# Where float32 weights are cast to bfloat16 over the first six passes, and when a reused row slot is refilled, in a hybrid encoder layer

### Which function is being tuned?

```
h = x
h = h + 0.5 * swiglu(rms_norm(h, ffn1_norm), ffn1_w_gate, ffn1_w_up, ffn1_w_down)
u = rms_norm(h, mix_norm) @ w_in
a = window_attention(q, k, v, sink)
p = multiscale_pool(pc, pool_w, pool_scale)
h = h + concatenate([a, p]) @ w_out
h = h + 0.5 * swiglu(rms_norm(h, ffn2_norm), ffn2_w_gate, ffn2_w_up, ffn2_w_down)
return rms_norm(h, final_norm)
```

### What was edited?

It consists of four parts.

1. Casts spread. Passes 0, 1 and 2 load every chunk with a cast from float32, pass 3 its second half (gate/up chunks 11 to 21, WD blocks 2 and 3), pass 4 all but gate/up chunks 0 to 5 and WD block 0. Layer 0's bfloat16 copies are stored half in pass 1 (chunks 0 to 10, WD blocks 0, 1) and half in pass 3, as steps of their own (`keep_gu`, `keep_wd`), asked for two chunks before TensorE reaches the slot. Layer 1's recasts move from pass 1 to pass 3 (6 chunks and 1 block) and pass 5 (16 and 3), one chunk or more apart, and no recast waits for another.
2. `load_h` of a reused slot is placed at x + 12 instead of x + 3.
3. The first four casts wait for the first four row tiles (`h_first`).
4. In pass 0 the first WD block, the constants, the row tiles 5 to 8 and their norms are placed later; WOUT and the final gain move to pass 1, the latter with its own semaphore.

The core of the diff:

```diff
+def gu_cast_load(s, c):
+    return s in (0, 1, 2) or (s == 3 and c >= 11) or (s == 4 and c >= 6)
+def wd_cast_load(s, b):
+    return s in (0, 1, 2) or (s == 3 and b >= 2) or (s == 4 and b >= 1)
+def gu_keep(s, c):
+    return (s == 1 and c < 11) or (s == 3 and c >= 11)
+def wd_keep(s, b):
+    return (s == 1 and b < 2) or (s == 3 and b >= 2)
+RECAST = {3: [("gu", c) for c in range(6)] + [("wd", 0)],
+          5: [("gu", c) for c in range(6, NCH)] + [("wd", b) for b in range(1, 4)]}
...
                 places.append((x + 0.1, ("load_gu", s * NCH + u[2] + 4)))
+                for kept_s, kept_c in [divmod(s * NCH + u[2] + 2, NCH)]:
+                    if gu_keep(kept_s, kept_c):
+                        places.append((x + 0.2, ("keep_gu", kept_s * NCH + kept_c)))
...
-                    places.append((x + 3, ("load_h", t + HS)))
+                    places.append((x + 12, ("load_h", t + HS)))
         if s == 0:
-            places.append((2.5, ("load_wd", 0)))
-            places += [(4.0 + 14 * k, ("load_const", k)) for k in range(5)]
-            places += [(3.5 + k, ("load_h", 5 + k)) for k in range(4)]
+            places += [(8.2, ("load_wd", 0)), (60.2, ("load_const", 0)), (84.2, ("load_const", 3)), (96.2, ("load_const", 1))]
         if s == 1:
-            for k in range(26):
-                c = k * 17 // 26
-                places.append((fills.index(("up", s, c, 0)) + 0.2 + 0.01 * k, ("recast", k, c)))
+            places += [(0.6, ("load_const", 2)), (30.2, ("load_const", 4))]
+        for k, what in enumerate(RECAST.get(s, [])):
+            c = k * 20 // len(RECAST[s])
+            places.append((fills.index(("up", s, c, 0)) + 0.2 + 0.01 * k, ("recast", what, s, c)))
...
-                if kind == "load_gu" and s[1] < NCH:
+                if kind == "load_gu" and s[1] < NPASS * NCH and gu_cast_load(*divmod(s[1], NCH)):
                     n = s[1]
-                    if n >= 4:
+                    ps, c = divmod(n, NCH)
+                    if n < 4:
+                        e.wait_ge(h_first[n], 16)
+                    else:
                         e.wait_ge(*full(*last_up(n - 4)))
-                        e.wait_ge(gu_kept[n % 4], 16 * (n // 4))
-                    e.dma_start(out=WGU[:, n % 4, :], in_=wgu_d[0][n]).then_inc(gu_cast[n % 4], 16)
+                        if gu_keep(*divmod(n - 4, NCH)):
+                            e.wait_ge(*gu_stored(n - 4))
+                    e.dma_start(out=WGU[:, n % 4, :], in_=wgu_d[PASSES[ps][0]][c]).then_inc(gu_cast[n % 4], 16)
...
+                    if (ps, c) == (4, 0):
+                        e.wait_ge(recast, 16 * len(RECAST[3]))
+                    if (ps, c) == (6, 0):
+                        e.wait_ge(recast, 16 * (len(RECAST[3]) + len(RECAST[5])))
```

More of the change, by code:

```diff
@@ L161, in order @@
                 places.append((x + 0.1, ("load_gu", s * NCH + u[2] + 4)))
+                for kept_s, kept_c in [divmod(s * NCH + u[2] + 2, NCH)]:
+                    if gu_keep(kept_s, kept_c):
+                        places.append((x + 0.2, ("keep_gu", kept_s * NCH + kept_c)))
+                for kept_b in range(4):
+                    if u[2] == BLOCKS[kept_b][3] and wd_keep(s, kept_b):
+                        places.append((x + 0.3, ("keep_wd", s * 4 + kept_b)))
             if u[0] == "down" and u[3] == pass_tiles(u[1])[-1] and u[4] == 1:
@@ L188, in order @@
         if nxt is not None and PASSES[nxt][0] == 0:
-            room = len(fills) - 8.0
             new = pass_tiles(nxt)
+            first = 40.0 if s == 0 else 6.0
+            room = len(fills) - 8.0 - first
             for i, t in enumerate(new):
-                x = 6.0 + (room - 6.0) * i / len(new)
+                x = first + room * i / len(new)
                 if nxt > 1:
                     places.append((max(0.0, x - 6.0), ("load_xs", t)))
+                else:
+                    places.append((x - 16.0, ("load_h", t)))
                 places += norm_steps(t, 0, x)
@@ L328, in build_program @@
         wd_cast, wd_in, wd_kept = sem("wd_cast"), sem("wd_in"), sem("wd_kept")
-        gu_recast = [sem(f"gu_recast{i}") for i in range(2)]
-        wd_recast = sem("wd_recast")
-        mask_in = sem("mask_in")
+        recast = sem("recast")
+        mask_in, gain_in = sem("mask_in"), sem("gain_in")
         id_in, small_in, tables_in, win_in, wout_in, pool_in = [
@@ L765, in pool_program @@
                 elif kind == "recast":
[L766 to L775 removed]
+                    _, (what, k), ps, c = s
+                    e.wait_ge(*full(*last_up(gu_number(ps, c))))
+                    if what == "gu":
+                        e.dma_start(out=wgu_b[1][k], in_=wgu_d[1][k]).then_inc(recast, 16)
+                    else:
+                        rs = slice(BLOCKS[k][0] * 128, (BLOCKS[k][-1] + 1) * 128)
+                        e.dma_start(out=wd_b[1][rs, :], in_=wd_d[1][rs, :]).then_inc(recast, 16)
                 elif kind == "rstd":
@@ new lines, in sync_program @@
+                    e.dma_start(out=WGU[:, n % 4, :], in_=wgu_b[PASSES[ps][0]][c]).then_inc(gu_in[n % 4], 16)
+                elif kind == "load_wd" and s[1] < 4 * NPASS and not wd_cast_load(*divmod(s[1], 4)):
+                    n = s[1]
+                    ps, blk = divmod(n, 4)
+                    rs = slice(BLOCKS[blk][0] * 128, (BLOCKS[blk][-1] + 1) * 128)
+                    e.wait_ge(*full(*last_down(n - 1)))
+                    if wd_keep(*divmod(n - 1, 4)):
+                        e.wait_ge(*wd_stored(n - 1))
+                    if PASSES[ps][0] == 0 and ps <= 5:
+                        e.wait_ge(*wd_stored((1 if blk < 2 else 3) * 4 + blk))
+                    e.dma_start(out=WD[:, 0:len(BLOCKS[blk]), :],
+                                in_=wd_b[PASSES[ps][0]][rs, :].rearrange("(c p) n -> p c n", p=128)).then_inc(wd_in, 16)
+                elif kind == "keep_gu":
+                    n = s[1]
+                    e.wait_ge(*gu_ready(n))
+                    e.dma_start(out=wgu_b[0][n % NCH], in_=WGU[:, n % 4, :]).then_inc(gu_kept[n % 4], 16)
+                elif kind == "keep_wd":
+                    n = s[1]
+                    chunks = BLOCKS[n % 4]
+                    e.wait_ge(*wd_ready(n))
+                    e.dma_start(out=wd_b[0][chunks[0] * 128:(chunks[-1] + 1) * 128, :].rearrange("(c p) n -> p c n", p=128),
+                                in_=WD[:, 0:len(chunks), :]).then_inc(wd_kept, 16)
@@ L848, in sync_program @@
                     e.dma_start(out=SIN[:], in_=sin_d).then_inc(tables_in, 16)
-                    e.dma_start(out=GFIN[:], in_=gfin_d).then_inc(tables_in, 16)
+                elif kind == "load_const" and s[1] == 4:
+                    e.dma_start(out=GFIN[:], in_=gfin_d).then_inc(gain_in, 16)
         block = E(nc.Block())
```

75 lines of the change are left out of this document (26 added, 49 removed).

### What does the profiler show before the change?

One profiled execution on the slowest core, in us unless ns is written; L12 is line 12 of the kernel. 1 busy time (PEld: TensorE's weight loads), 2 busy tenths in 40 slices (PEclk: granted clock), 3 DMA queues, 4 the chain that ended last, 5 costly groups with the idle time before them and its releaser, 6 DMA issues.

```text
span 2619.3 us, 39272 instructions; the slowest of 8 cores (2587.4 to 2619.3 us)
## 1 busy us (share of the span) xinstructions
PE 2337.9 (89%) x12708; PEld 1133.9 (43%) x12708; DVE 1380.9 (53%) x2381; ACT 805.9 (31%) x1541; POOL 185.5 (7%) x401
## 2 busy tenths in 40 slices
PE   4668688797999979999899979999899988999995
PEld 3434243343444434444444434444344434544442
DVE  2324355355664557544665546655575446657543
ACT  2111234112442234312443124422343124434311
POOL 2100000001000010000100010000100000000100
PEclk8878799998999989999999989999899999999998
DMA  9988879644325432354324443254423543333442
GB/s 196 199 175 187 145 139 129 186 154 165 105 89 177 152 138 93 117 163 167 129 93 148 151 165 103 92 170 152 145 96 116 165 156 129 113 105 115 135 152 81
DMA packets 120052, 366.03 MB, mean 140 GB/s; under 512 B 9584, under 2 KB 10096, under 8 KB 119280
## 3 DMA queue, kind: packets, MB, share of 16 engines
q1 hardware_dynamic: 98352, 280.28, 33.1%
q0 software_dynamic: 21504, 83.24, 16.0%
HBM read 369.64 MB, written 51.38 MB: 161 GB/s over the span
## 4 chain that ended last, share of the span: by engine, by line
PE 73%; DMA 14%; DVE 4%; issue 4%; POOL 2%; ACT 2%; another core or an unknown queue 0%; SPq 0%; DVEq 0%; POOLq 0%; ACTq 0%
PE ps L430 40%; PE ps L442 19%; PE ps L465 5%; PE ps L551 4%; DMA out<-H 3%; DMA wgu2b<-wgu 3%; DMA WGU<-wgu 3%; DMA WGU<-wgu1b 2%; PE ps L499 2%; PE ps L453 1%; DMA H<-x 1%; DMA wgu1b<-WGU 1%; DVE H L731 1%; POOL RS L782 1%; PE ps L487 1%
## 5 line engine op out<-in xcount | busy, mean ns | idle before, releaser
L430 PE MATMUL ps<-XNT,WGU 128*128 128x512 bf16 (+2 forms) x5984 | 1314.6, 376 | 82.8 <-DMA WGU<-wgu1b 42.1
L430 PEld LDWEIGHTS ps<-XNT,WGU 128*128 128x128 bf16 x5984 | 585.5, 100 | 713.8 <-issue 154.4
L442 PE MATMUL ps<-WD,HID 128*128 128x512 bf16 x2816 | 650.4, 381 | 1.2 <-DVE HID L648 1.2
L565 ACT ACTIVATE TH<-ps 128x512 f32<-128x512 f32 (+1 forms) x374 | 213.1, 570 | 1077.0 <-PE ps L430 1076.8
L643 DVE SCALAR_TENSOR_TENSOR SG<-TH,ps 128x512 bf16<-128x512 f32 (+1 forms) x374 | 244.7, 654 | 527.1 <-ACT TH L565 526.0
L660 DVE SCALAR_TENSOR_TENSOR H<-ps,H 128x512 f32<-128x512 f32 x512 | 349.7, 689 | 207.3 <-PE ps L442 207.0
L442 PEld LDWEIGHTS ps<-WD,HID 128*128 128x128 bf16 x2816 | 267.0, 98 | 317.3 <-issue 23.5
L648 DVE TENSOR_TENSOR HID<-ps,SG 128x512 bf16<-128x512 f32 (+1 forms) x374 | 247.0, 660 | 179.6 <-PE ps L430 162.3
L610 ACT ACTIVATE P<-SC,NM 128x385 bf16<-128x385 f32 (+1 forms) x256 | 154.1, 604 | 207.1 <-DVE NM L705 206.4
L465 PE MATMUL ps<-WIN,XNTB 128*128 128x288 bf16 (+2 forms) x768 | 153.6, 344 | 15.4 <-DVE XNTB L665 15.4
L779 POOL TENSOR_SCALAR SS<-SS 128x1 f32<-128x1 f32 x128 | 29.9, 234 | 1920.4 <-ACT JUNK L572 1918.2
(11 more groups left out here) (56 smaller groups left out, 964.3 us busy)
## 6 DMA issues: line engine op xcount, KB each, us to landing
WGU<-wgu2b SPq DMA_DIRECT2D x176, 512.0 KB, 3.6
WGU<-wgu1b SPq DMA_DIRECT2D x154, 512.0 KB, 3.5
WD<-wd2b SPq DMA_DIRECT2D x16, 1536.0 KB, 7.5
WD<-wd1b SPq DMA_DIRECT2D x14, 1536.0 KB, 8.6
WD<-wd2b SPq DMA_DIRECT2D x16, 1280.0 KB, 6.5
WD<-wd1b SPq DMA_DIRECT2D x14, 1280.0 KB, 6.8
out<-H POOLq DMA_DIRECT2D x32, 512.0 KB, 3.3
H<-x POOLq DMA_DIRECT2D x27, 512.0 KB, 4.6
```

The lines of the kernel that those rows point to most:

```text
L430: i = e.matmul(out=PS[bank(*s)][:, 0:nn], lhsT=w[:, 0 if kind == "gate" else 1, k, :], rhs=XNT[ps % 2][:, k, o:o + nn], start=(k == 0), st ...
L442: i = e.matmul(out=PS[bank(*s)][:], lhsT=HID[:, hid_slot(ps, c), li * 128:(li + 1) * 128], rhs=WD[:, ci, nh * 512:(nh + 1) * 512], start=( ...
L565: e.activation(out=TH[:, k % 2, 0:nn], in_=PS[bank(*s)][:, 0:nn], func=AF.Tanh, scale=0.5).then_inc(tanh_done, 1)
```

### What were the times without the change?

| what | value |
|---|---|
| median of the runs | 2617.3 us (lowest 2616.66) |
| the profiled execution, its own time | 2620.8 us |
| its span, slowest core | 2619.3 us |
| spans of the eight cores | 2587.4 to 2619.3 us |
| granted clock of TensorE, mean of each core | 0.953 to 0.958 |
| TensorE, matmuls busy | 2337.9 us, 89% |
| VectorE, ScalarE, POOL busy | 53%, 31%, 7% |
| memory read and written by the core | 369.64 MB, 51.38 MB |

### Faster or slower?

The edit saved 4.6% of the run time.

The changed kernel takes 2491.6 us, median of four runs (2488.2 to 2510.2), beside 2616.7 of the kernel before in the same job. The ratio of the means is 0.954, with a 95% interval of 0.948 to 0.960. It is faster by 125 us, where 174 were forecast; 2491.6 lies within the range of 2380 to 2515. The profiled execution took 2494.0 us, its span, on core 7, is 2492.5. Executions in which a die stood at a lower clock are left out, and the experiments told without an interval rest on one undisturbed execution each. Rows of an experiment are of its slowest core.

A forecast was written before the change was run, and what follows sets the result against it. Taken as bounds: TensorE in passes without attention, DMA and POOL's waits at copies, recasts and stores elsewhere. -116 by pass 7, -15.4 in passes 7, 9 and 11 each, -11.5 in 13: -174 from 2617.3, 2443 us; range 2380 to 2515.

The forecast's parts named there:

- Covered: In pass 1, 158 us of DMA hides beside 181 of TensorE, 2 us for the first load; saving 133 by pass 2.
- The slower rival: POOL stands at copies in 21 casts of passes 1 and 3, 16 us each: 336 us more, 2779 us; chance 0.05.
- the forecast's own signs of being wrong: Passes 2 and 4 at 116, pass 1's first gate past 190, POOL waiting at copies, or odd passes still at 188.
- The start: At the kernel's start, the first gate matmul comes at 24 us, between 20 (rows undisturbed) and 31 (no gain).
- Pass 0: Copies leave; TensorE's own work is 135 us, late chunks add about 3 and 9; pass 1 starts at 171, saving 71.
- Passes 2 and 4: Casts land late behind WD blocks: pass 2 is 116.2 + 12.4 + 3.4 for XS rows = 132, pass 4 is 124.
- Pass 3: 190 less 15.4 for rows, plus 6 for casts, copies and recasts outrunning the load lead in its second half: 181.
- Passes 5 and 6: 189 us of DMA beside 174, plus three unbounded WD recasts, add 20 us to 174 + 116: 310.
- Rows read later: POOL's 88.3 us of waits for stores go in full: 15.4 saved in odd passes 3 to 11, 11.5 in pass 13.
- DMA keeps up: Rival: casts stream faster than measured, so passes 0 to 6 take TensorE's own time: 2379 us; chance 0.16.
- The finals stay the limit: Rival: VectorE's finals still hold score evictions after store waits go, half of the 88.3 stays: 2487 us; chance 0.08.
- Queues collide: Rival: recasts cost passes 3 and 5 64 us instead of 26, passes 2 and 4 add 17 each: 2515; chance 0.16.

The follow-up runs named there:

- the first experiment: The kernel before with only load_h of a reused slot moved from x + 3 to x + 12: 2538.9 us, ratio 0.972.

### Why the prediction held in its range and not in its sum

The forecast saved 174 us, the profiled spans 126.8. The table's differences to the start of pass 7 make 35.4 of the missing 47, and passes 7 to 15 the rest.

**The step that failed: pass 1, "Covered".** Its TensorE time was sized rightly: 181 and 2 for the first load were forecast, and 183.7 is what it takes where no copy is in the way (both kernels that moved the copies). What failed is that 158 us of DMA beside 181 of TensorE were called hidden because a load leads by three chunks. At the start of the pass a WD cast, WOUT, the casts and the copies meet, the engines are full (DMA share 0.99 from 205 to 215 us), and copies are late although the share over the whole pass is 0.74. That cost 18.5 us on core 7.

**The slower rival acted, in small.** POOL waiting at copies was one of the forecast's own signs of being wrong, and it came. The argument against it, that a copy is asked for some 16 us before the cast comes up, did not hold for six of the 21 casts. Five stood 43.6 us for a copy, 8.7 each and not 16, and the sixth some 15. The mechanism was the one named, POOL at copies with rstd queued behind, and it did not reach the 11 places from which it would have decided.

**The start**, 24 forecast, 27.3 measured: the fourth row landed later than the 11 us that the forecast put down, POOL left its fourth cast at 15.95, and the first XN began at 17.59, not 13.5. **Pass 0**, 147 and 152.0: the lateness came as forecast, 11.2 us of waits for casts in three places where 12 were put down. The 135 us for TensorE's own work holds at full clock: with a fifth slot core 5 takes 135.6 us for the pass, 135.21 of them busy, at clock 1.00. In the changed kernel TensorE was busy for 140.54 us at 0.96, and for that the forecast had no term.

**Passes 2 and 4.** The 132 came out at 132.5, in the main by the mechanism named: TensorE waited for casts behind three of the four WD blocks, 11.0 us together where 12.4 were forecast for four, and most of it goes with one more chunk in hand. That the sum met so closely is luck. The 3.4 us for rows of XS show as no wait of their own, and TensorE's work took 121.24 us at clock 0.96 instead of 116.2, which had no term. In pass 4 the forecast missed 4.7 us on core 7 and 1.8 to 12.9 on the others. The largest wait of TensorE there, 7.55 us on core 7, was for the WD cast that POOL had held back for a copy.

**Pass 3**, 181 and 180.4: the size was right on core 7, the reason was not. The 6 us were put down because casts, copies and recasts together would outrun the lead of a load, but TensorE waits for no transfer in this pass. Its 5 us over the 175.1 of pass 7 lie at the end, behind the sixth cast. So it was pass 1's mechanism again. **Passes 5 and 6**, 310 and 313.9 (306.4 to 307.6 on the other cores): of the two reasons the one about the WD recasts, "with nothing to bound them", is what the rows show, for TensorE's long wait lies behind them wherever they are put. What the volume of 189 us adds by itself stays open.

**Rows read later.** The wait for the store went, most of the idle time of TensorE with it, and passes 7, 9 and 11 stand at 175.1 to 175.2 where 172.2 to 175.6 were forecast. The 15.4 is four times, the 11.5 three times the mean of 88.3 us in 23 places, and POOL did wait so long, 14.5 to 16.1 us in the passes with four loads and 11.4 in pass 13. What failed is to take all of it as TensorE's: passes 7 and 11 gave 12 to 13 and pass 13 4.2, where TensorE still waits 5.7 us for VectorE's score evictions. Together with passes 3 and 5 the row edit alone gave 77 instead of 88.5.

**The other rivals.** *DMA keeps up* fell for this kernel: passes 0, 2 and 4 are all above TensorE's own time. With a fifth slot single cores come down to it or near it (135.6 us in pass 0, 117.0 in pass 4), so much of what held the casts back was their lead and not their rate. The Trainium skill's "HBM Reference", section "Specifications (TRN2)", gives some 358 GB/s to each of two cores that share a memory. The trace stays below that for these casts: pass 0 with five slots, its DMA share at 0.96 to 0.98, wrote 160 to 167 GB/s on cores 1 and 5, which is at most 334 of float32 read. *The finals stay the limit* fell with the first experiment. *Queues collide* was half right in kind: 14.1 us of TensorE's waits in pass 5 were for chunk loads beside recasts. That fits the Trainium skill's "DMA: Bandwidth & Descriptors", section "Queues, rings and completion order", on engines that take turns between queues packet by packet, though no run here shows the turns themselves. The 72 us by which that rival was priced, 38 more in passes 3 and 5 and 17 more in each of passes 2 and 4, did not come there.

### What carries over to other kernels?

Sum DMA against compute not over a pass, but over the stretch in which transfers of one kind meet: half of the copies cost 18 us in the first half of pass 1 and the other half nothing in its second. An engine that issues DMAs and also does small sums for others (here POOL and rstd) can turn a late transfer that it waits for into a stall of the whole chain, so look at what is queued behind each wait. Work that is spread to relieve one stretch fills the next, as pass 3 took back most of what exchanging the halves won in pass 1. So move it until the rows of every stretch show room: five slots, exchanged halves and split recasts together gave 2446.5 us where the change gave 2491.6.
